# Latent attention: probabilities turned in 32x32 blocks on VectorE and moved through DRAM

**Profiler page.** The page is one execution under the profiler, slowest core; times in us unless marked ns, Lnnn a source line. Parts: engine busy times, 40 slices in busy tenths (PEclk is TensorE's granted clock), DMA queues, the critical chain, the costliest instruction groups (busy, mean ns, idle before and its releaser), DMA issues.

```text
span 2658.7 us, 42561 instructions
## 1 busy us (share of the span) xinstructions
PE 2646.4 (100%) x14592; PEld 2285.8 (86%) x14592; DVE 1901.7 (72%) x2966; ACT 1387.8 (52%) x2082; POOL 158.5 (6%) x274
## 2 busy tenths in 40 slices
PE   9999999999999999999999999999999999999998
PEld 7888888888888888888888888888888888888887
DVE  6766778888778777776777657666787575675675
ACT  5555467775556555565545545555554343443443
POOL 4000000000000111000000000000046000000000
PEclk9999999999999999999999999999999999999999
DMA  7655565555673545665555555555556656556553
GB/s 293 197 188 189 191 220 182 180 191 185 189 252 127 177 143 162 203 207 188 179 191 177 184 188 184 171 180 177 195 185 206 197 185 192 196 184 200 190 184 132
DMA packets 120301, 501.20 MB, mean 189 GB/s; under 512 B 9328, under 2 KB 9712, under 8 KB 82704
## 3 DMA queue, kind: packets, MB, share of 16 engines
q1 hardware_dynamic: 115312, 479.76, 54.0%
q0 software_dynamic: 3744, 17.94, 2.1%
q10 hardware_dynamic: 1152, 2.31, 0.2%
HBM read 492.58 MB, written 7.38 MB: 188 GB/s over the span
## 4 chain that ended last, share of the span: by engine, by line
PE 96%; DVE 1%; ACT 1%; DMA 1%; issue 0%; DVEq 0%; SPq 0%; ACTq 0%
PE pj L1948 43%; PE pj L1954 22%; PE pj L1978 7%; PE pj L1982 7%; PE pj L1981 7%; PE mx L1948 1%; PE pj L2420 1%; DMA raw<-in_w_mem 1%; PE mx L1954 1%; PE mx L2378 1%; PE mx L1996 1%; PE pj L2137 0%; ACT w_hi L556 0%; DVE w_lo L1022 0%; PE pj L2423 0%; PE mx L2307 0%
## 5 line engine op out<-in xcount | busy, mean ns | idle before, releaser
L1022 DVE TENSOR_TENSOR w_lo<-raw,w_hi 128x1024 fp32r<-128x1024 f32 (+1 forms) x1010 | 1134.1, 1129 | 479.7 <-ACT w_hi L556 466.8
L556 ACT ACTIVATE w_hi<-raw 128x1024 fp32r<-128x1024 f32 (+1 forms) x1010 | 981.1, 977 | 713.3 <-PE pj L1948 325.9
L1948 PE MATMUL pj<-hs,w_hi 128*128 128x512 f32 x3664 | 1161.8, 398 | 0.4 <-DVE gen L1035 0.2
L1954 PEld LDWEIGHTS pj<-hs,w_lo 128*128 128x128 f32 x3664 | 688.3, 188 | 161.9
L1954 PE MATMUL pj<-hs,w_lo 128*128 128x256 f32 x3664 | 720.3, 278 | 0.0
L1948 PEld LDWEIGHTS pj<-hs,w_hi 128*128 128x128 f32 x3664 | 561.3, 189 | 4.9 <-issue 1.9
L1948 PE MATMUL pj<-ys,w_hi 128*128 128x512 f32 x1200 | 377.2, 396 | 0.3 <-DVE w_lo L1095 0.3
L563 ACT ACTIVATE half<-pj 128x256 f32<-128x256 f32 x355 | 134.6, 379 | 339.1 <-PE pj L1954 319.6
L1954 PEld LDWEIGHTS pj<-ys,w_lo 128*128 128x128 f32 x1200 | 225.4, 188 | 53.2
L1954 PE MATMUL pj<-ys,w_lo 128*128 128x256 f32 x1200 | 236.0, 278 | 0.0
L1978 PE MATMUL pj<-w_hi,ys 128*128 128x512 f32 x560 | 218.4, 390 | 0.0
(11 more groups left out here) (376 smaller groups left out, 2327.2 us busy)
## 6 DMA issues: line engine op xcount, KB each, us to landing
raw<-in_w_up SPq DMA_DIRECT2D x64, 1024.0 KB, 4.8
raw<-in_w_down SPq DMA_DIRECT2D x64, 1024.0 KB, 5.7
raw<-in_w_ssd SPq DMA_DIRECT2D x48, 1024.0 KB, 4.9
raw<-in_w_ret_a SPq DMA_DIRECT2D x48, 1024.0 KB, 4.8
raw<-in_w_ret_b SPq DMA_DIRECT2D x48, 1024.0 KB, 4.8
raw<-in_w_out SPq DMA_DIRECT2D x64, 640.0 KB, 3.9
raw<-in_w_gate SPq DMA_DIRECT2D x32, 1024.0 KB, 4.8
raw<-in_w_mla SPq DMA_DIRECT2D x32, 512.0 KB, 3.6
```

The source lines that it names most:

```text
L556: A(hi, w, ACT.Copy).then_inc(hi_ready, 1)
L1022: TT(lo, w, hi.bitcast(F32), ALU.subtract).then_inc(split_ready, 1)
L1948: ins = mm(bank, w_hi[:, s + g, u], moving[t], start=opens and t == 0, stop=False)
L1954: ins = mm(bank[:, 0:T], w_lo[:, s + g, u], moving[t][:, 0], start=False, stop=closes and t == order[-1])
```

**Timings so far.**

- time, median of 3: 2660.44 us (2660.18 to 2660.67)
- time of the profiled execution: 2660.41 us
- span of the profiled execution: 2658.7 us
- TensorE busy (matmul): 2646.4 us, 100%
- VectorE / ScalarE / GpSimd busy: 72% / 52% / 6%
- granted TensorE clock, mean: 0.999
- DMA, mean: 189 GB/s
- stretch 852 to 1080 us: TensorE / VectorE / ScalarE / GpSimd busy: 227.81 / 177.86 / 132.74 / 34.33 us
- stretch 852 to 1080 us: DMA: 0.52 busy, 160 GB/s
- GpSimd's rotary work of the turns starts at: 954.70, 982.52, 1010.34, ... us

**Task.**

```python
def odd_layer(x, mem_n, positions, norm_w, w_in, ...):
    ...
    q = (rms_norm(c_q, mla_q_norm_w) @ mla_w_uq).reshape(b_, l_, MLA_HEADS, MLA_NOPE + MLA_ROPE)
    kv = (rms_norm(c_kv, mla_kv_norm_w) @ mla_w_ukv).reshape(b_, l_, MLA_HEADS, MLA_NOPE + MLA_V)
    q_nope, q_rope = q[..., :MLA_NOPE], rope(q[..., MLA_NOPE:], positions)
    k_nope, v = kv[..., :MLA_NOPE], kv[..., MLA_NOPE:]
    ...
    y_c = causal_block_attention(q_full, k_full, v) * jax.nn.silu(z_c)
    y_m = memory_attention(mq, mem_n, w_mk, w_mv) * jax.nn.silu(mz)
    return x + jnp.concatenate([y_c, y_m], axis=-1) @ w_out
```

**Patch.** In turns 0 to 6 TensorE no longer transposes the probabilities. ScalarE scales them instead of VectorE; VectorE turns them in place in blocks of 32x32; GpSimd's queue saves them to a DRAM tensor (384 KB), and when that has landed four further DMAs bring them back to `pt_` in pieces of 32 columns (128 bytes), so that each block stands where the full transpose wants it. TensorE multiplies the values by them in panel 3 of the next turn instead of panel 0. The last turn (`closing`) keeps the transposes on TensorE and the copy on ScalarE. The buffer `pt_` has moved. The diff, cut to its core:

```diff
...
         cum_rows = nc.dram_tensor("cum_rows", [64, P], F32).ap()
         kv_spill = nc.dram_tensor("kv_spill", [P, 2048], F32).ap()
         x_spill = nc.dram_tensor("x_spill", [P, 16 * T], F32).ap()
+        probs_turned = nc.dram_tensor("probs_turned", [8, P, 768], F32).ap()
         gain_spill = nc.dram_tensor("gain_spill", [1, D], F32).ap()
 
         ident, ones, upto, after = (con[:, CONST[n][0]:CONST[n][1]] for n in ("ident", "ones", "upto", "after"))
...
                     body(i)
             if last < n:
                 body(last)
+
+
+        def attention(engine, body):
+
+            last = SHAPES["mla"][1] - 1
+            body(0, opening=True)
+            with engine.Fori(1, last) as i:
+                body(i)
+            body(last, closing=True)
 
 
         NORM = {"ssd": 0, "b_latent": 4, "q": 5, "kv": 6, "b_final": 7, "b_ret": 8, "ret_a": 9, "ret_b": 13, "b_mlp": 17}
...
         qsq = [w.rearrange("p (a t) -> p a t", a=2) for w in (qsq_, gen[:, 3584:4096])]
 
         qn_, kn_, vt_, vrow_, zz_, zt_, qr, qro = carve(1024, [512] * 6 + [256] + [256])
-        s_, pt_, mask = kv[:, 0:768], xflat[:, 3200:3968], xflat[:, 1536:1920]
+        s_, pt_, mask = kv[:, 0:768], xflat[:, 2048:2816], xflat[:, 1536:1920]
         qn, kn, vtm = ([w[:, 0:256], w[:, 256:512]] for w in (qn_, kn_, vt_))
 
 
...
             pool.wait_ge(S["mem_scores"], 8)
             pool.dma_start(mask, mla_mask).then_inc(S["mask_loaded"], 16)
 
-            def mla_body(i):
+            def mla_body(i, opening=False, closing=False):
+                if opening:
+                    rope(i)
+                    turned(i)
+                    pool.wait_ge(S["y_mem"], 8)
+                    pool.dma_start(xflat[:, 0:1536], x_spill[:, 0:1536]).then_inc(S["x_loaded"], 16)
+                    return
+                rope(i)
+                if not closing:
+                    turned(i)
+
+            def turned(i):
+
+                pool.wait_ge(S["mem_pt"], Count(4, 2, 1)(1, 1))
+                pool.wait_ge(S["mla_blocks"], i * 1 + 1)
+                held_back(220)
+                pool.dma_start(probs_turned[i], s_).then_inc(S["probs_saved"], 16)
+                pool.wait_ge(S["probs_saved"], i * 16 + 16)
+                held_back(221)
+                src = probs_turned[i].rearrange("(q x) (b m y) -> m x b q y", q=4, b=6, m=4)
+                dst = pt_.rearrange("p (b q y) -> p b q y", b=6, q=4)
+                with nc.allow_non_contiguous_dma(reason="pieces of 32 columns"):
+                    for m in range(4):
+                        pool.dma_start(dst[32 * m:32 * m + 32], src[m]).then_inc(S["mla_pt_copied"], 16)
+
+            def held_back(k):
+                one = ones[0:1, 0:1]
+                nc.gpsimd.tensor_tensor(small[0:1, k:k + 1], one, one, ALU.mult)
+
+            def rope(i):
                 pool.wait_ge(evacuated, outputs("mla", i)(2, 1 + NB))
                 for h in range(4):
                     a, b = 32 * h, 32 * (h ^ 1)
                     ins = nc.gpsimd.tensor_tensor(qro[a:a + 32], qr[b:b + 32], sinT[b:b + 32], ALU.mult)
                 ins.then_inc(S["rope_turned"], 1)
-            mla_body(0)
-            pool.wait_ge(S["y_mem"], 8)
-            pool.dma_start(xflat[:, 0:1536], x_spill[:, 0:1536]).then_inc(S["x_loaded"], 16)
-            run(pool, "mla", mla_body, 1)
+            attention(pool, mla_body)
             pool.wait_ge(S["x_loaded"], 48)
             pool.wait_ge(S["y_mla"], 8)
             pool.dma_start(xflat[:, 1536:], x_spill[:, 1536:]).then_inc(S["x_loaded"], 16)
...
                     if j == 3:
                         copy_half("mla", i, 3)
                     split("mla", i, j, 0)
+                    if j == 6:
+                        act.wait_ge(S["mla_inverse"], i * 1 + 1)
+                        for u in range(2):
+                            for q, a, b in ((0, 0, 128), (1, 128, 384)):
+                                k = 8 + 2 * u + q
+                                e = s_[:, 384 * u + a:384 * u + b]
+                                ins = A(e, e, ACT.Copy, scale=pstat[:, k:k + 1])
+                        ins.then_inc(S["mla_probs_scaled"], 1)
                     if j == 3:
                         copy_half("mla", i, 4)
                     if j < 3:
...
                         act.drain().then_inc(evacuated, 1)
                     if j == 5:
                         copy_half("mla", i, 6)
+                    if closing and j == 7:
+                        act.wait_ge(S["mla_pt"], 1)
+                        A(pt_.rearrange("p (u c) -> p u c", u=2), mx[:, 3:5, 0:384],
+                          ACT.Copy).then_inc(S["mla_pt_last"], 1)
                     if j == 7:
-                        act.wait_ge(S["mla_pt"], i * 1 + 1)
-                        A(pt_.rearrange("p (u c) -> p u c", u=2), mx[:, 3:5, 0:384],
-                          ACT.Copy).then_inc(S["mla_pt_copied"], 1)
                         copy_half("mla", i, 7)
                     split("mla", i, j, 1)
                 act.wait_ge(evacuated, O(7, 1 + NB))
                 A(zt_, zz_, ACT.Tanh, scale=0.5).then_inc(S["mla_tanh"], 1)
-            mla_body(0, True)
-            run(act, "mla", mla_body, 1)
+            attention(act, mla_body)
             residual("out1", 2)
 
             def ret_body(name, first):
...
                         TS(pstat[:, 0:4], pstat[:, 0:4], -MLA_SCALE, None, ALU.mult).then_inc(S["mla_shift"], 1)
                     if j == 6:
                         dve.wait_ge(S["mla_probs"], i * 1 + 1)
-                        v.reciprocal(pstat[:, 8:12], pstat[:, 4:8])
-                        dve.drain()
-                        for u in range(2):
-                            for q, a, b in ((0, 0, 128), (1, 128, 384)):
-                                k = 8 + 2 * u + q
-                                e = s_[:, 384 * u + a:384 * u + b]
-                                ins = TS(e, e, pstat[:, k:k + 1], None, ALU.mult)
-                        ins.then_inc(S["mla_probs_scaled"], 1)
+                        v.reciprocal(pstat[:, 8:12], pstat[:, 4:8]).then_inc(S["mla_inverse"], 1)
                     if j == 3:
                         evac("mla", i, 3, kn[0])
                     split("mla", i, j, 0)
...
                         dve.drain().then_inc(S["qk_ready"], 1)
                     elif j < 3:
                         evac("mla", i, j, (qn[0], qn[1], qr)[j])
+                    elif j == 6 and not closing:
+                        dve.wait_ge(S["mla_probs_scaled"], i * 1 + 1)
+                        v.transpose(s_, s_).then_inc(S["mla_blocks"], 1)
                     elif j in (5, 7):
                         g = (j - 5) // 2
                         evac("mla", i, 6 + g, zz_[:, T * g:T * g + T], scale=rstd[:, 0:T])
                     split("mla", i, j, 1)
                     if opening and j == 7:
                         mem_gate(1)
-            mla_body(0, True)
-            run(dve, "mla", mla_body, 1)
+            attention(dve, mla_body)
             mla_gate(8)
             v.memset(ones_r.bitcast(F32), 1.0)
             dve.wait_ge(S["x_loaded"], 48)
...
                       {8: lambda: mem_values(0)} if j == 2 else {})
             memq_body(1, {0: {8: lat_sum(3, kvsq[:, 0])}})
 
-            def mla_values(i):
-
-                pe.wait_ge(S["mla_pt_copied"], i * 1)
+            def mla_values(i, last=False):
+
+                if last:
+                    pe.wait_ge(S["mla_pt_last"], 1)
+                else:
+                    pe.wait_ge(S["mla_pt_copied"], i * 64)
                 for u in range(2):
                     mm(mx[:, 5, T * u:T * u + T], vrow_[:, 128 * u:128 * u + 128], pt_[:, 384 * u:384 * u + 256],
                        start=True, stop=False)
...
                              pt_[:, 384 * u + 256:384 * u + 384], start=False, stop=True)
                 ins.then_inc(S["mla_pv"], 1)
 
-            def mla_body(i, opening=False):
+            def mla_body(i, opening=False, closing=False):
                 O = outputs("mla", i)
                 kv_t, q_t, h_t = tiles(lat, 0, 4), tiles(lat, 4, 10), tiles(hs, 0, 16)
 
...
                     pe.wait_ge(evacuated, O(6, 1 + NB))
                     mem_values(1)
 
-                inside = {5: {4: scores}, 7: {5: turned}}
+                inside = {5: {4: scores}}
                 if opening:
-                    inside = {5: {4: scores, 10: lambda: turn_probs(1)}, 7: {0: last_memory_values, 5: turned}}
+                    inside = {5: {4: scores, 10: lambda: turn_probs(1)}, 7: {0: last_memory_values}}
                 else:
-                    inside |= {0: {4: lambda: mla_values(i)}}
+                    inside |= {3: {4: lambda: mla_values(i)}}
+                if closing:
+                    inside |= {7: {5: turned}}
                 for j in range(8):
                     if opening and j == 3:
                         pe.wait_ge(S["lat_ready"], 10)
...
```

(7 more changed lines are left out.)

**Effect.** The edit cost 2.8% of the run time.

The kernel with the change takes 2733.35 us (median of four, 2732.24 to 2735.15) against 2660.38 us before: a ratio of 1.0275, 95% interval 1.0262 to 1.0288, or 73 us more. All of it lies in the eight turns: GpSimd's load of the residual right behind them began at 1090.06 us in the trace before and begins at 1163.16 us after. A steady turn, taken from one save to the next, is 38.14 us long (963.64 to 1001.78) where it was 27.82 us.

What follows compares the result with a forecast made beforehand. TensorE was taken to bound the attention turns; seven times a 5.5 us wait less 0.66 us gained made 34 us more, so 2694 us, range 2660 to 2736 us, with a 0.77 chance of slower by over 0.2%.

Steps and rivals of the forecast that it cites:

- the chain behind VectorE's blocks: Seven attention turns: save about 3 us with its wait, then four return DMAs about 9 us; probabilities ready near 958.
- TensorE bounds: Eight attention turns: TensorE busy without a gap, other engines with room, so only what leaves or delays TensorE counts.
- the gain is small: TensorE without the transposes: 0.66 us back in each of seven turns, 4.6 us or 0.17%.
- a wait for the return: TensorE in panel 2/3 wants the probabilities at 952.6, has them near 958; waits about 5.5 us a turn.
- no way round it: Opposite case: pieces over all queues land within 3 us of the save, no wait, 2656 us; within 0.2% had chance 0.18.
- such delays: Smaller delays of weight splits behind the new ScalarE work, taken as swallowed by TensorE's wait; no size of their own.

**Why the prediction was right in its direction and gave less than half of the loss.**

Forecast were 2694 us (2660 to 2736), 34 us more than before; measured were 2733.35 us, 73 us more. Two of its terms failed: the chain behind VectorE's blocks, which it gave 12.3 us and which took 16.2, and the lower clock behind each wait, which it put at nothing and which cost about 14 us in all.

**The main cause.** The change makes TensorE, which had no gap in these turns, wait once a turn for the turned probabilities. They go by two DMAs in a row through DRAM, and from VectorE's last block to the product with the values that takes 16.2 us, of which TensorE stands for about 7.9 (3.27 in the first turn). With the product made independent of the returned tile, and all of the new work and traffic kept, the kernel took 2667.05 us instead of 2733.35: the wait and what follows from it are 66 of the 73 us.

**Right: TensorE bounds, and the gain is small.** The forecast gave seven turns without transposes 4.6 us, from the 0.66 us that they lengthened two tiles by; the same two tiles take 0.70 us now (960.61 to 961.31) instead of 1.36. The values moved from panel 0 to panel 3 at no gain, as was said; that their leaving uncovers a wait at panel 1 was not seen, and is told below.

**Right: a wait for the return, with no way round it.** The forecast named this wait as the loss and put it at about 5.5 us a turn. It had the blocks ready at 945.7, which is 0.9 us behind the start of panel 0 when the transposes are taken off (945.45 in the trace before, less 0.66); measured were 0.9 us too (962.91 against 962.00). They took 0.98 us on VectorE where it said 0.9, and the scaling 1.48 us on ScalarE where it said 1.4.

**Wrong in size: the chain behind the blocks.** The forecast gave it 12.3 us, about 3 for the save with its wait and about 9 for the return. Measured were 0.7 us of hand-over on GpSimd, 4.8 for the save, 0.5 of hand-over again and 10.2 for the return, together 16.2. The rows it rested on were a store of 256 KB at 2.5 us and one of tiny elements at 12.5 us, taken at other places of the program; the second was taken beside weight loads, but what the DMA engines would be doing at this place entered neither step. They were full, 0.90 to 1.04 busy over the 8 us behind the return's issue, and SP's queue, which brings the weights, had 78% of them. With the weight loads of the turns cut to one tile of each panel, the save took 2.7 us to land instead of 4.8, the return's DMAs 3.0 instead of 6.6, and the chain 9.4 us: it is 6.8 us shorter without the weights. The forecast put the return's length down to its 3,072 small pieces; read as whole rows the return landed in 5.1 us instead of 6.6, and the kernel took 2726.82 us, only 6.5 less. So that the return's 10.2 us came near the 9 of the forecast is in the main luck. The Trainium skill, "DMA: Bandwidth & Descriptors", in the section on queues, rings and completion order, says that a DMA engine with work in several queues takes them in turn, a packet from each. The trace agrees in so far as weight panels of 1 MB also land later here, in 7.1 us instead of 4.8, while those of 384 KB do not (3.2 us, before 3.6). The same page of the Trainium skill, under the anatomy of one DMA, fits a fixed 2.0 us and the bytes at 436 GB/s; that would give the save 2.9 us, an estimate from that page. The 2.7 us without the weights agree, the 4.8 us beside them do not.

**Missed: the clock behind the wait.** The sum had no term for it. In the six later turns the granted clock fell from 1.00 to 0.50, from 2.4 to 1.2 GHz, while TensorE stood; in the turn at 963 us it was 0.50 from 977 to 981, though the values had begun at 979.17, and 1.00 from 983. In the first turn TensorE stood for only 3.27 us and the values began at 1.00, at 902.48; there the clock fell behind the wait, and was 0.50 from 904 to 906. From the start of the values to the first tile of panel 5 it took 7.24 us in the first turn (902.48 to 909.72), 7.22 in the turn at 963 us (979.17 to 986.39), and 7.71, 8.49, 7.67, 7.43 and 8.29 in the other five. The same stretch with the weights cut, where TensorE stood for 1.11 us and the clock stayed at 1.00, took 5.69 us (958.64 to 964.33). So such a wait costs 1.5 to 2.8 us beyond its length, 14.2 us in the seven turns. The Trainium skill, "TensorE: Matmul & The Clock Gate", Part 1, has the half rate as the state of an idle array, from which work frees it. The six later turns agree; in the first the fall came after TensorE had gone on.

**Missed, and small: a wait of 1.1 us at panel 1.** The bank that panel 1 writes is free only when VectorE has taken the gate out of it. VectorE now turns the blocks (961.93) and then makes two low parts (from 962.83 to 964.41) before it comes to that, and TensorE waits 1.13 us at 965.40. The values, 1.22 us long, would have hidden nearly all of that wait if they still stood in panel 0, before it. The forecast held that the long wait would swallow such delays. It does: without this one TensorE would only have come to the values that much earlier and waited longer there. It shows by itself where the long wait is gone: the kernel whose values wait for no DMA is 6.7 us slower than before, and seven of these waits are 7.2 us of its trace.

**The sum as it should have stood**, for the turn at 963 us: 7.92 + 1.13 of waits, 1.5 at the low clock, less 0.66, is 9.9 us, where the turn grew by 10.3. Over the whole the waits in the trace (60.2 us) and the low clock (14.2) less the gain (4.6) make 70 of 73 us; the other 3 us are not put down to any line here. The forecast had 38.5 us for the waits (seven times 5.5), nothing for the clock and the same gain, so 22 us are missing in its waits and 14 in the clock.

**Without the save.** With the pieces taken from a tensor that lay in DRAM already (the first turn's probabilities), so that the save and its wait fell away in six turns, the kernel took 2682.97 us, and TensorE waited for the return about 1.3 us in each of them. Beside the weight loads two DMAs in a row do not fit into the 8.3 us that this order leaves between the blocks and the values (962.9 to 971.2); one nearly does. That kernel is still 22.6 us slower than the one before, and one that gets each turn's own probabilities without the save was not run.

**What to carry to other kernels.**

A job taken off the bounding engine is worth its own length, here 0.66 us a turn, and what replaces it has to fit into the time until the result is wanted. Before a DMA is put into such a chain, read the DMA share of the very stretch in which it will run: the same two transfers landed 2.1 and 3.6 us later here beside weight loads than without them. A wait on TensorE that is long enough for the granted clock to fall should be priced at its length and the slow work behind it, here 1.5 to 2.8 us a wait.

**What the runs showed of the hardware that was not expected.**

- The size of the return's runs in DRAM mattered less than the weights beside it: 128 bytes against 3 KB moved the landing from 6.6 to 5.1 us, the weights beside it from 6.6 to 3.0.
- GpSimd needed 3.42 us to issue four DMAs of 768 pieces each, and 2.25 us for four of 32 rows.
- After a wait for a DMA the first two matmuls of the values took 1.22 us at a granted clock of 0.50, and 0.70 us at 1.00. The low clock cost 1.5 to 2.8 us behind each of the seven waits, and behind the shortest of them (3.27 us) it set in only after TensorE had gone on, at the same price of 1.5 us.
